# Strassen slots in the first FFN as well, and the S5 tables made in its first part and kept in DRAM

## Chip, cores and metric

The kernel runs on one core of a Trainium2 chip. The metric is the time of one launch on the device in microseconds (us); below, a number without a unit is in us. TensorE (PE in the profile) does matrix products, VectorE (DVE) and ScalarE (ACT) elementwise work, GpSimd (POOL) elementwise work too, and SyncE (SP) issues the DMAs.

## What is computed

One layer of a decoder that mixes three kinds of sequence layer, in fp32, for 512 prompt tokens and 32 sample tokens (8 sequences of 4) that share the weights, T = 544 tokens in all:

```python
x = x + 0.5 * rmsnorm(swiglu(rmsnorm(x, norm_g[0]), w1, w3, w2), norm_g[1])
mo, st = mixer(rmsnorm(x, norm_g[2]), w_in, ...)
x = x + rmsnorm(mo, norm_g[3])
x = x + 0.5 * rmsnorm(swiglu(rmsnorm(x, norm_g[4]), w1, w3, w2), norm_g[5])

def swiglu(x, w1, w3, w2):
    return (silu(x @ w1) * (x @ w3)) @ w2
```

D_MODEL is 1024 (8 tiles of 128), D_FF 2816 (22 hidden tiles of 128). The mixer projects x to 25 units of 128 columns, feeds four mLSTM heads, 16 groups of an S5 state space layer and a short convolution, and projects back by W_out. The S5 layer needs tables that depend on parameters alone: sines and magnitudes of the angles (`er`, `ei`, `magt`), powers of the state matrix times B and times C (`vst`, `ca`), turned powers of B (`vin`) and the taps of the short range (`kt`).

## The kernel before, in words

**Products.** Each fp32 product is made as three on TensorE in a rounded fp32 format: hi x hi, hi x lo and lo x hi. For a weight unit SP loads 128 x 1024 numbers into one of two buffers `raw` (`load`, L565), ScalarE casts them to `wh` (`split`, L706 to L710), and VectorE subtracts to `wl` (`lo_part`, L1352 to L1354). TensorE then runs `unit` (L2576 to L2585): 8 tiles x 3 products x 2 halves of 272 tokens. Every unit is named by a running number u, and its ring buffer is u % 2.

**First FFN (L2702 on TensorE).** The 22 hidden tiles come in `PARTS = (8, 8, 6)`. For each tile two up units (W1, W3), 96 matmuls, then 8 down units over the tiles of the part, added into y by VectorE (`down_evac`, L1377 to L1383). In the last part the first four down units are whole and the other four are done by halves of the tokens (`half_units`, L2590 to L2610), so that sums of squares over y (`post_sums`, L2617), their spread to all partitions (`post_spread`, L2622) and the entry into the next stage (`enter`, L2679) can follow the first half while the second is made. The weights of these four have buffers of their own, cast at L716 and subtracted at L1360.

**Second FFN (L2804 on TensorE).** `PARTS2 = (5, 6, 6, 5)`. Part 0 is plain. For the others each tile is a slot of seven products `p1` to `p7` (`product`, L2751) by Strassen's scheme in Winograd's form: 2 x 2 blocks of the weights by 2 x 2 blocks of x, 7 x 4 x 3 = 84 matmuls where a plain tile has 96. A slot's two weight units come together as `pair`; VectorE forms sums of quarters (`sum_13`, `sum_2`, `sum_4`, L1445 to L1467), ScalarE casts them (`hi_g` L812, `hi_12` L821, `hi_3` L828, `hi_a22` L835, `hi_4` L844) and VectorE subtracts (`low`, L1469 to L1472). Partial results are kept by ScalarE in between (`keep_p1` L856, `keep_p5` L863, `keep_u2` L870). The forms of x, four base and three combined, are made once in part 0's down units from the normalised x (`normed`, `form_sums`, `hi_form`, `hi_base`, `lo_form`, L1547); `down_copy` (L896) takes part 0's y out. At a part's end the first two down units are mixed with the last slot's `p4`; unit 2 uses the PSUM banks of unit 0, and so waits until that is copied out. With parts of 6 tiles the down units read weights of 768 columns, with 5 of 640. The end (`boundary(2)`) is like the first FFN's, with the sums of squares at L1711 to L1731.

**S5 tables.** VectorE works out scalars between units of the first FFN's parts (`s5_scalars`, L1919 to L1948), GpSimd the angles (L2424 to L2445), ScalarE their sines in part 1 (`angles`, L732 to L735), GpSimd the powers of C and then of B (`powers`, L2492 to L2504, from L2506), TensorE turns the powers of B and makes the taps between parts 1 and 2 (`s5_tables`, L2872, 44 small matmuls and transposes), ScalarE copies the result out (`tables`, L737). GpSimd tells others with `signal`, a memset that raises a semaphore (L2419). All these tables stay in SBUF until the mixer.

**Order.** Every engine's instructions are in the order of its own Python function (`_(spe)`, `_(act)`, `_(dve)`, `_(pool)`, `_(pe)`), with semaphores between the engines; nothing reorders them. SP issues a load when the cast and subtraction of the unit two before it have ended.

## Time and profile before

| | us |
|---|---|
| median of 3 runs | 1067.16 (1066.69 to 1067.69) |
| the profiled execution: its time | 1065.74 |
| the profiled execution: its span | 1064.0 |
| busy in the span: TensorE, VectorE, ScalarE, GpSimd | 1051.5, 633.5, 415.7, 95.5 |
| granted TensorE clock, mean | 1.000 |

The span is what the profiler recorded from first to last instruction; the profiled execution took 1.7 us more than its span, and 1.4 less than the median. A mean clock of 1.000 is the full 2.4 GHz throughout.

### The profile page before, as it was taken

To read this page: it belongs to the slowest core of one execution; us is meant where nothing else is said; L and a number is where in the kernel's file an instruction comes from. 1 tells how busy PE (TensorE), PEld (TensorE's weight loads), DVE (VectorE), ACT (ScalarE), POOL (GpSimd) and SP (SyncE) were. 2 spreads that over 40 slices of the span, in tenths; PEclk is the share of its full clock that TensorE was granted. 3 is DMA by queue.
4 is the path that set the end of the run, shared out by engine and by line. 5 is a ranking of instruction groups with operands and counts; after the bars stand their busy time and mean duration, and the time that the engine had idled before them with its cause. 6 is when DMAs were issued, how large, how long until landed. Compare 5 with 4: busy or idle time off the path is not lost.

```text
span 1064.0 us, 21160 instructions
## 1 busy us (share of the span) xinstructions
PE 1051.5 (99%) x8741; PEld 1038.0 (98%) x8741; DVE 633.5 (60%) x1083; ACT 415.7 (39%) x652; POOL 95.5 (9%) x169
## 2 busy tenths in 40 slices
PE   8999999999999999999999999999999999999997
PEld 7999999999999999999999999999999999999997
DVE  6444533433333348797457776978587558557746
ACT  5322214222122244431255643535455235424542
POOL 0000624930000000070000000000000000000000
PEclk9999999999999999999999999999999999999999
DMA  7223222232322241122421116023332232323122
GB/s 253 91 79 95 83 83 96 79 99 79 95 80 83 73 121 65 60 72 92 159 84 61 60 61 228 23 89 132 107 113 88 78 111 91 109 61 106 39 75 85
DMA packets 31508, 99.39 MB, mean 93 GB/s; under 512 B 3780, under 2 KB 6212, under 8 KB 31304
## 3 DMA queue, kind: packets, MB, share of 16 engines
q1 hardware_dynamic: 31432, 98.33, 28.4%
q8 instruction: 54, 0.88, 0.3%
q14 instruction: 22, 0.18, 0.1%
HBM read 93.58 MB, written 4.74 MB: 92 GB/s over the span
## 4 chain that ended last, share of the span: by engine, by line
PE 94%; DMA 2%; DVE 2%; ACT 1%; issue 1%; SPq 0%; DVEq 0%; ACTq 0%
PE ps L2585 50%; PE ps L2751 17%; PE ps L2820 10%; PE ps L2610 4%; PE ps L2679 3%; PE ps L3180 2%; DMA raw<-w 1%; PE ps L2697 1%; PE ps L2617 1%; PE ps L2622 1%; DMA x<-xT 1%; PE ps L3004 0%; DMA raw<-win 0%; PE ps L2963 0%; PE ps L3095 0%
## 5 line engine op out<-in xcount | busy, mean ns | idle before, releaser
L1354 DVE TENSOR_TENSOR wl<-raw,wh 128x1024 fp32r<-128x1024 f32 (+2 forms) x119 | 138.3, 1162 | 238.9 <-ACT wh L710 238.1
L710 ACT CAST wh<-raw 128x1024 fp32r<-128x1024 f32 (+2 forms) x119 | 116.7, 981 | 305.1 <-PE ps L2585 256.4
L2585 PE MATMUL ps<-xh,wh 128*128 128x272 f32 x1072 | 223.4, 290 | 1.0 <-DVE k L2009 1.0
L2585 PE MATMUL ps<-xl,wh 128*128 128x272 f32 x1072 | 221.3, 288 | 0.0
L2585 PE MATMUL ps<-xh,wl 128*128 128x272 f32 x1072 | 221.2, 288 | 0.0
L2585 PEld LDWEIGHTS ps<-xh,wh 128*128 128x128 f32 x1072 | 168.1, 188 | 2.1 <-issue 1.4
L2585 PEld LDWEIGHTS ps<-xl,wh 128*128 128x128 f32 x1072 | 168.5, 189 | 0.0
L2585 PEld LDWEIGHTS ps<-xh,wl 128*128 128x128 f32 x1072 | 167.7, 189 | 0.0
L2820 PE MATMUL ps<-hh,wh 128*128 128x272 f32 x312 | 64.8, 289 | 0.9 <-DVE wl L1354 0.9
L2820 PE MATMUL ps<-hl,wh 128*128 128x272 f32 x312 | 64.6, 288 | 0.0
L2820 PE MATMUL ps<-hh,wl 128*128 128x272 f32 x312 | 64.4, 287 | 0.0
L2585 PE MATMUL ps<-hh,wh 128*128 128x272 f32 x304 | 63.2, 289 | 0.3 <-DVE hl L1375 0.3
L2585 PE MATMUL ps<-hl,wh 128*128 128x272 f32 x304 | 62.7, 287 | 0.0
L2585 PE MATMUL ps<-hh,wl 128*128 128x272 f32 x304 | 62.7, 287 | 0.0
L725 ACT CAST hh<-dve_t 128x544 fp32r<-128x544 f32 (+1 forms) x44 | 28.5, 648 | 70.7 <-DVE dve_t L1373 42.9
L2820 PEld LDWEIGHTS ps<-hh,wh 128*128 128x128 f32 x312 | 48.7, 188 | 1.1 <-DVE wl L1354 1.1
L2820 PEld LDWEIGHTS ps<-hl,wh 128*128 128x128 f32 x312 | 49.2, 188 | 0.0
L2820 PEld LDWEIGHTS ps<-hh,wl 128*128 128x128 f32 x312 | 48.8, 188 | 0.0
L2585 PEld LDWEIGHTS ps<-hl,wh 128*128 128x128 f32 x304 | 47.9, 188 | 0.0
L2585 PEld LDWEIGHTS ps<-hh,wh 128*128 128x128 f32 x304 | 47.5, 188 | 0.5 <-DVE hl L1375 0.5
L2585 PEld LDWEIGHTS ps<-hh,wl 128*128 128x128 f32 x304 | 47.5, 188 | 0.0
L2751 PE MATMUL ps<-base_lo,wh 128*128 128x272 f32 x136 | 39.4, 290 | 0.0
(574 smaller groups left out, 2262.9 us busy)
## 6 DMA issues: line engine op xcount, KB each, us to landing
raw<-w SPq DMA_DIRECT2D x68, 512.0 KB, 3.6
pair<-w SPq DMA_DIRECT2D x34, 512.0 KB, 4.5
raw<-win SPq DMA_DIRECT2D x25, 512.0 KB, 3.7
raw<-w SPq DMA_DIRECT2D x24, 384.0 KB, 3.1
raw<-w SPq DMA_DIRECT2D x16, 320.0 KB, 2.9
...
```

The lines of the kernel that those rows point to most:

```text
L710: nc.scalar.copy(wh[par][:, 0:cols], raw[par][:, 0:cols]).then_inc(hi_done, 1)
L725: nc.scalar.copy(hh[:, mi, :], dve_t[:, s]).then_inc(h_hi, 1)
L1354: V.tensor_tensor(wl[par][:, 0:cols], raw[par][:, 0:cols], wh[par][:, 0:cols].bitcast(F32), ALU.subtract).then_inc(split_done, 1)
L2585: last = mm(ps[:, bank + s, 0:HALF], w[:, kk * P:(kk + 1) * P], a[:, kk, s * HALF:(s + 1) * HALF], start=(kk == 0 and i == 0), stop=(kk == ...
L2610: ins = mm(ps[:, banks[i], 0:HALF], w[:, kk * P:(kk + 1) * P], a[:, c], start=(kk == 0 and j == 0), stop=(kk == n - 1 and j == 2))
L2617: ins = mm(ps[:, bank, at + n:at + n + 1], src[:, s * HALF + lo:s * HALF + lo + P], ones, start=True, stop=True)
L2622: return mm(ps[:, bank, at:at + w], stat[:, S_R + n:S_R + n + 1].to_broadcast([P, P]), ident[:, P - w:P], start=True, stop=True)
L2679: ins = mm(ps[:, enter_bank(b, c) + s, 0:HALF], w[:, kk * P:(kk + 1) * P], a[:, kk, part(s)], start=(kk == 0 and j == 0), stop=(kk == KD - ...
L2697: ins = mm(ps[:, 2 * c + s, 0:HALF], w[c][:, kk * P:(kk + 1) * P], a[:, kk, part(s)], start=(kk == 0 and i == 0), stop=(kk == KD - 1 and i ...
L2751: ins = mm(ps[:, bank, 0:HALF], a[:, cut], f[:, kk], start=(first and kk == 0 and i == 0), stop=(kk == KH - 1 and i == 2), skip_group_chec ...
L2820: ins = mm(ps[:, down_set(p) + 2 * (m % 2) + s, 0:HALF], w[:, kk * P:(kk + 1) * P], a[:, kk, part(s)], start=(kk == 0 and i == 0), stop=(k ...
L3180: ins = mm(ps[:, 2 * ((m + 1) % 2) + s, 0:HALF], w[(OUT_BASE + m) % 2][:, kk * P:(kk + 1) * P], a[:, s * HALF:(s + 1) * HALF], start=(firs ...
```

## The change

- The first FFN gets parts `PARTS1 = (8, 5, 5, 4)`: 8 plain tiles in part 0, then 14 tiles as Strassen slots. The functions for slots, forms and part ends take the FFN's number and serve both. Units of the first FFN fall from 68 to 48, since a slot's weights are loaded as pairs.
- Before, only SiLU's input was scaled by the token's 1/rms in the first FFN; the other factor's was left to the norm behind it, with its eps scaled to match (`S_EV`). Now `scaled` puts it in (VectorE, one more operation for each plain tile) and `S_EV` is gone. `normed` makes the normalised x, 8 operations, at tiles 5 and 6 of part 0.
- The S5 scalars are all made by the third tile; the two groups of sines come at tiles 4 and 5. GpSimd makes the powers of B ahead of those of C and signals four times. TensorE turns the powers of B (`s5_turns`) ahead of down unit 2 of part 0 and makes the taps (`s5_taps`) ahead of unit 6. The last form is made behind down unit 7, and slot 0's casts of S4 and A22 behind it.
- The tables' space is used by slots and forms in between: SP stores the tables to DRAM in part 0 (`tables_out`) and brings them back (`tables_in`) at the end of the first FFN's last part, two halves of 856 KB, and between the mixer's first units: parameters from `mix_g` on (759 KB), powers of B (786 KB), powers of C (1 MB), the rest. VectorE waits for the first four (`tab_in` 64) at step 4 of the mixer, TensorE for the others in `gate_turn`.
- At the end of the first FFN the casts of the down weights 4 to 7 wait for unit 3, and the sums of squares and the spread stand a little later among the half units. The last part has 4 tiles, so its down weights have 512 columns for 768. In the part ends, with n tiles, min(8 - n, n - 1) tiles of unit 1 come ahead of unit 0's last.

The diff, cut to its core:

```diff
-PARTS = (8, 8, 6)
+PARTS1 = (8, 5, 5, 4)
 PARTS2 = (5, 6, 6, 5)
-assert sum(PARTS) == FT and sum(PARTS2) == FT and PARTS2[-1] <= PARTS[-1]
-NG = sum(PARTS2[1:])
+PARTS = (PARTS1, PARTS2)
+PLAIN = (PARTS1[0], PARTS2[0])
+HMAX = max(PARTS1 + PARTS2)
...
+STAGE_AT = (0, FT - PLAIN[0])
...
-FFN_UNITS = 2 * FT + KD * len(PARTS)
+FFN_UNITS = 2 * PLAIN[0] + KD * len(PARTS1)
...
+            def tables_out(m):
+
+                if m == 1:
+                    spe.wait_ge(f_ready, 1)
+                    spe.dma_start(tab_rows[:, 0:NTAB - 256], tabs[:, 0:NTAB - 256]).then_inc(tab_out, 16)
+                if m == 5:
+                    spe.wait_ge(tab_evac, 1)
+                    spe.dma_start(vin_rows[:, 0:1024], vin_new[0][:]).then_inc(vin_out, 16)
+                    spe.dma_start(vin_rows[:, 1024:1536], vin_new[1][:]).then_inc(vin_out, 16)
+                    spe.dma_start(cb_rows, cb_part).then_inc(vin_out, 16)
+                if m == 7:
+                    spe.wait_ge(f_ready, 4)
+                    spe.dma_start(ca_rows, ca_flat(can)).then_inc(ca_out, 16)
+                    spe.wait_ge(tab_evac, 2)
+                    spe.dma_start(tab_rows[:, NTAB - 256:NTAB], ktn[:]).then_inc(ca_out, 16)
+
+            def tables_in(i):
+
+                if i == 0:
+                    spe.wait_ge(tab_out, 16)
+                    spe.wait_ge(ca_out, 32)
+                    spe.wait_ge(vin_out, 48)
+                    spe.wait_ge(a22_lo, STAGE_AT[1])
+                    spe.wait_ge(g_lo, STAGE_AT[1])
+                    spe.dma_start(tabs[:, 0:NTAB // 2], tab_rows[:, 0:NTAB // 2]).then_inc(tab_in, 16)
+                if i == 1:
+                    spe.dma_start(tabs[:, NTAB // 2:], tab_rows[:, NTAB // 2:]).then_inc(tab_in, 16)
+                if i == 2:
+                    spe.wait_ge(p3_done, STAGE_AT[1])
+                    spe.dma_start(prm[:, PRM["mix_g"][1]:], A["prm"][:, PRM["mix_g"][1]:]).then_inc(tab_in, 16)
+                if i == 3:
+                    spe.wait_ge(p7_done, STAGE_AT[1])
+                    spe.dma_start(vin[:].rearrange("p l h r c -> p (l h r c)"), vin_rows).then_inc(tab_in, 16)
+                if i == 4:
+                    spe.wait_ge(p4_done, STAGE_AT[1])
+                    spe.dma_start(ca_flat(ca), ca_rows).then_inc(late_in, 16)
+                if i == 5:
+                    spe.dma_start(cb_part, cb_rows).then_inc(late_in, 16)
+                    spe.dma_start(cst2[:], A["cst2"]).then_inc(late_in, 16)
...
+                    for m in range(2, KD):
+                        if p == 0 and f == 0:
+                            tables_out(m - 1)
+                            if m == 4:
+                                load_pair(0)
+                        down(m)
+                        if p == len(PARTS1) - 1 and f == 0 and m in (5, 7):
+                            tables_in((m - 5) // 2)
...
                 load(u, u % 2, A["win"][i])
+                if i < 2:
+                    tables_in(2 + i)
+                if i in (4, 5):
+                    tables_in(i)
...
+            def plain_end_1(down):
+
+                hi_base(0, 0, xn[:, 0, 0])
+                hi_base(0, 1, xn[:, 1, 0])
+                hi_form(0, 1, form_hi_t[:, 2], form_t3[:], 1.0)
+                down(2)
+                down_copy(0, 0)
+                hi_base(0, 2, xn[:, 1, 1])
+                down(3)
+                down_copy(0, 1)
+                table_v()
+                hi_form(0, 2, form_hi_t[:, 0], xn[:, 0, 1], 1.0)
+                hi_form(0, 3, form_hi_t[:, 1], form_t24[:], -1.0)
+                down(4)
+                down_copy(0, 2)
+                down(5)
+                down_copy(0, 3)
+                down(6)
+                down_copy(0, 4)
+                down(7)
+                table_k()
+                act.wait_ge(f_ready, 4)
+                hi_form(0, 4, form_hi_t[:, 3], form_t24[:], 1.0)
+                down_copy(0, 5)
+                hi_3(0)
+                hi_g(0)
+                down_copy(0, 6)
+                hi_12(0)
+                down_copy(0, 7)
+                hi_4(0)
+                hi_a22(0)
...
+                        if f == 0:
+                            for t in range(3, n):
+                                up_split(2 * t + 2) if t < n - 1 else down(0)
+                                silu(f, t)
+                                up_split(2 * t + 3) if t < n - 1 else down(1)
+                                hidden_hi(hb + t, t % 2, t)
+                                if t in (4, 5):
+                                    angles(t - 4)
+                            plain_end_1(down)
...
-                split_to(u1 + 4, w[0][0], u1 + 2 if b == 0 else u1 + 4, cols)
-                split_to(u1 + 5, w[1][0], u1 + 2 if b == 0 else u1 + 4, cols)
+                split_to(u1 + 4, w[0][0], u1 + 4, cols)
+                split_to(u1 + 5, w[1][0], u1 + 4, cols)
...
+            def plain_1(down):
+
+                lo_to(2, third_w[0])
+                sum_squares(0)
+                lo_to(3, fourth_w)
+                s5_scalars(0)
+                up_lo(0, 4)
+                input_scale(0)
+                dve.wait_ge(r_copied, 1)
+                up_first(0, 0)
+                scaled(0, 0)
+                gated(0, 0)
+                up_first(0, 1)
+                hidden_lo(0, 0, 0)
+                up_lo(0, 5)
+                scaled(0, 1)
+                gated(0, 1)
+                hidden_lo(1, 1, 1)
+                up_lo(0, 6)
+                up_first(0, 2)
+                s5_scalars(1)
+                up_lo(0, 7)
+                scaled(0, 2)
+                gated(0, 2)
+                hidden_lo(2, 0, 2)
+                s5_scalars(2)
+                for t in range(3, PLAIN[0]):
+                    last = t == PLAIN[0] - 1
+                    down(0) if last else up_lo(0, 2 * t + 2)
+                    up_first(0, t)
+                    scaled(0, t)
+                    down(1) if last else up_lo(0, 2 * t + 3)
+                    gated(0, t)
+                    hidden_lo(t, t % 2, t)
+                    if t in (5, 6):
+                        for kk in range(4 * (t - 5), 4 * (t - 4)):
+                            normed(0, kk)
+                dve.wait_ge(tab_out, 16)
+                form_sums(0, 0)
+                form_sums(0, 1)
+                lo_form(0, 0, base_lo_t[:, 0], xn[:, 0, 0], base_hi_t[:, 0], 1.0)
+                lo_form(0, 1, base_lo_t[:, 1], xn[:, 1, 0], base_hi_t[:, 1], 1.0)
+                lo_form(0, 2, form_lo_t[2][:], form_t3[:], form_hi_t[:, 2], 1.0)
+                down(2)
+                lo_form(0, 3, base_lo_t[:, 2], xn[:, 1, 1], base_hi_t[:, 2], 1.0)
+                dve.wait_ge(f_ready, 2)
+                form_sums(0, 2)
+                down(3)
+                lo_form(0, 4, form_lo_t[0][:], xn[:, 0, 1], form_hi_t[:, 0], 1.0)
+                lo_form(0, 5, form_lo_t[1][:], form_t24[:], form_hi_t[:, 1], -1.0)
+                form_sums(0, 3)
+                down(4)
+                down(5)
+                sum_13(0)
+                sum_2(0)
+                down(6)
+                sum_4(0)
+                down(7)
+                lo_3(0)
+                lo_g(0)
+                lo_12(0)
+                dve.wait_ge(unit_used, down_unit(0, 0, KD - 1) + 3)
+                lo_form(0, 6, form_lo_t[3][:], form_t24[:], form_hi_t[:, 3], 1.0)
+                lo_4(0)
+                lo_a22(0)
...
+                    dve.wait_ge(tab_in, 64)
...
-            for n in range(SUB):
-                src = [cbd[:, r] if n == 0 else ca[:, n - 1, r] for r in range(2)]
-                powers([ca[:, n, r] for r in range(2)], src, True)
             for n in range(SUB - 1):
                 src = [bst[:, r] if n == 0 else vst[:, n - 1, r] for r in range(2)]
                 powers([vst[:, n, r] for r in range(2)], src, False)
             signal(f_ready)
+            for n in range(SUB):
+                src = [cbd[:, r] if n == 0 else can[:, n - 1, r] for r in range(2)]
+                powers([can[:, n, r] for r in range(2)], src, True)
+                if n >= SUB - 2:
+                    signal(f_ready)
...
-                        if (i, kk) == ((5, 1) if b == 0 else (4, n - 2)):
+                        if (i, kk) == ((5, 2) if b == 0 else (4, n - 2)):
                             post_sums(b, 0)
-                        if (i, kk) == ((5, 4) if b == 0 else (5, 2)):
+                        if (i, kk) == ((6, 1) if b == 0 else (5, 2)):
...
-                        down(1, range(0, 8 - n))
+                        ahead = min(8 - n, n - 1)
+                        down(1, range(0, ahead))
                         down(0, range(n - 1, n))
-                        down(1, range(8 - n, n))
-                    whole = p < len(PARTS2) - 1
+                        down(1, range(ahead, n))
+                    whole = p < len(PARTS1) - 1
...
+                        if f == 0 and p == 0:
+                            if m == 2:
+                                s5_turns()
+                            if m == 6:
+                                s5_taps()
...
+            def s5_turns():
+
+                pe.wait_ge(f_ready, 2)
+                pe.wait_ge(cst_in, 16)
                 for n in range(SUB - 1):
                     for half in range(2):
                         for r in range(2):
                             at = (2 * half + r) * P
-                            nc.tensor.transpose(ps[:, 4 + n, at:at + P],
-                                                vst[:, n, r, 4 * half:4 * half + 4].rearrange("p j c -> p (j c)"), ident)
+                            ins = nc.tensor.transpose(ps[:, n, at:at + P],
+                                                      vst[:, n, r, 4 * half:4 * half + 4].rearrange("p j c -> p (j c)"), ident)
+                ins.then_inc(tab_done, 1)
+
+            def s5_taps():
+
+                pe.wait_ge(f_ready, 3)
```

How the order changes at three places. The names are tiles of SBUF: `raw`, `pair` loaded weights, `wh` cast weights, `sums` sums of quarters, `s3`, `s_hi`, `a22` cast sums and quarters, `ps` PSUM.

GpSimd, where the powers of C end and those of B begin; before:

```order
L2497 TENSOR_TENSOR ang<-ca,s5p 128x256
L2498 TENSOR_TENSOR ang<-ca,s5p 128x256
L2500 TENSOR_TENSOR ca<-ang 128x256
L2501 TENSOR_TENSOR ang<-ca,s5p 128x256
L2502 TENSOR_TENSOR ang<-ca,s5p 128x256
L2504 TENSOR_TENSOR ca<-ang 128x256
L2497 TENSOR_TENSOR ang<-bst,s5p 128x256
L2498 TENSOR_TENSOR ang<-bst,s5p 128x256
L2500 TENSOR_TENSOR vst<-ang 128x256
```

and now, from the start of the powers:

```order
L2530 TENSOR_SCALAR cbd<-prm 64x8x16 x2
L2600 TENSOR_TENSOR ptmp<-bst,s5p 128x256
L2601 TENSOR_TENSOR ptmp<-bst,s5p 128x256
L2603 TENSOR_TENSOR vst<-ptmp 128x256
...
L2607 TENSOR_TENSOR vst<-ptmp 128x256
L2523 MEMSET stat 128x1
L2600 TENSOR_TENSOR ptmp<-cbd,s5p 128x256
L2601 TENSOR_TENSOR ptmp<-cbd,s5p 128x256
L2603 TENSOR_TENSOR can<-ptmp 128x256
```

The 18 operations for the powers of B have moved ahead of the 24 for those of C, and a signal (the memset) stands between them.

ScalarE at the entry into the first Strassen part; before, in the second FFN, which is the only place with one:

```order
L812 CAST wh_55<-pair_149 128x1024
L896 COPY y<-ps 128x544
L821 CAST wh_54<-sums 128x1024
L896 COPY y<-ps 128x544
L856 COPY dve_t<-ps 128x272
L828 CAST s3b_hi<-sums 128x512
L863 COPY act_t<-ps 128x272
```

and now, in the first FFN:

```order
L855 CAST wh_54<-pair_152 128x1024
L947 COPY y<-ps 128x544
L864 CAST wh_55<-sums 128x1024
L947 COPY y<-ps 128x544
L892 CAST s_hi<-sums 128x512
L883 CAST a22a_hi<-pair_152 128x512
L904 COPY dve_t<-ps 128x272
L874 CAST s3b_hi<-sums 128x512
L911 COPY act_t<-ps 128x272
```

Two casts, of S4 and A22 of slot 0, stand between the last copy of y and the copy of the first product; in the second FFN they come earlier.

SP at the end of the first FFN; before, the last pass of the loop over down units and the first loads of the mixer (ISA, REGISTER_ALU and branches belong to the loop):

```order
L568 DMA raw_52<-w_0 128x768
L567 REGISTER_ALU
L568 ISA
L568 DMA raw_53<-w_0 128x768
L613 REGISTER_ALU
L613 COMPARE_AND_BRANCH
L568 DMA raw_52<-win 128x1024
L568 DMA raw_53<-win 128x1024
```

and now:

```order
L616 DMA raw_52<-w_0 128x512
L616 DMA raw_53<-w_0 128x512
L660 DMA tabs<-tab_rows 128x1672
L616 DMA raw_52<-w_0 128x512
L616 DMA raw_53<-w_0 128x512
L662 DMA tabs<-tab_rows 128x1672
L616 DMA raw_52<-win 128x1024
L665 DMA prm<-prm 128x1482
L616 DMA raw_53<-win 128x1024
L668 DMA vin<-vin_rows 128x1536
L616 DMA raw_52<-win 128x1024
```

Four reloads of tables and parameters stand in the queue of the weight loads.

## Rows read from the trace of the kernel before

**Rows 1.** Page, busy time of each engine: us, share of the span, instructions.

```profile
PE 1051.5 (99%) x8741; PEld 1038.0 (98%) x8741; DVE 633.5 (60%) x1083; ACT 415.7 (39%) x652; POOL 95.5 (9%) x169
```

**Rows 2.** Chain that ended last, in order of time: start, us, what.

```profile
302.08 72.42 PE ps L2585 x576
...
766.26 61.81 PE ps L2751 x492
831.85 33.92 PE ps L2820 x270
...
1018.82 1.52 PE ps L2751 x12
```

**Rows 3.** Timeline at part ends: start, us, engine, line, operation [idle before <-releaser].

```profile
374.32 0.41 PE L2585 MATMUL ps<-hh,wh 128*128 128x272 f32 x2
...
837.47 0.72 DVE L1383 TENSOR_TENSOR y<-ps,y 128x544 f32<-128x544 f32 x1
...
1026.53 0.49 PE L2820 MATMUL ps<-hh,wh 128*128 128x272 f32 x2 [0.90 <-DVE wl L1354]
...
1027.76 0.82 DVE L1354 TENSOR_TENSOR wl<-raw,wh 128x640 fp32r<-128x640 f32 x1 [1.34 <-ACT wh L710]
```

**Rows 4.** Chain, end of the first FFN and entry to the mixer, 385 to 437.

```profile
385.04 0.97 DVE wl L1354
...
405.30 0.83 PE ps L2617 x6
...
413.30 2.26 PE ps L2679 x18
...
437.46 1.23 PE ps L2617 x12
```

**Rows 5.** Timeline of VectorE at 115, of ScalarE at 86, 119 and 174.

```profile
114.99 0.20 DVE L1948 RECIPROCAL s5p<-s5p 128x8 f32<-128x8 f32 x1
...
86.34 0.65 ACT L725 CAST hh<-dve_t 128x544 f32 x1 [2.02 <-DVE dve_t L1373]
...
119.37 1.05 ACT L710 CAST wh<-raw 128x1024 fp32r<-128x1024 f32 x1 [4.98 <-PE ps L2585]
...
174.02 0.64 ACT L735 ACTIVATE er<-er 128x516 f32<-128x516 f32 x1
```

**Rows 6.** Timeline of GpSimd, and of VectorE at 192.

```profile
138.95 2.14 POOL L2445 TENSOR_TENSOR angd<-ang 128x516 f32<-128x516 f32 x1
...
188.09 0.62 POOL L2497 TENSOR_TENSOR ang<-cbd,s5p 128x256 f32<-128x256 f32 x1
...
192.83 1.60 POOL L2498 TENSOR_TENSOR ang<-ca,s5p 128x256 f32<-128x256 f32 x1
...
207.95 0.98 POOL L2497 TENSOR_TENSOR ang<-bst,s5p 128x256 f32<-128x256 f32 x1
...
223.09 0.10 POOL L2419 MEMSET stat<- 128x1 f32 x1
...
192.62 1.34 DVE L1354 TENSOR_TENSOR wl<-raw,wh 128x1024 fp32r<-128x1024 f32 x1 [4.14 <-ACT wh L710]
```

**Rows 7.** Timeline of ScalarE and VectorE, entry into part 1 of the second FFN.

```profile
769.34 0.39 ACT L856 COPY dve_t<-ps 128x272 f32<-128x272 f32 x1 [1.42 <-PE ps L2751]
...
767.44 1.23 DVE L1472 TENSOR_TENSOR wl<-sums,wh 128x1024 fp32r<-128x1024 f32 x1 [2.55 <-ACT wh L821]
...
745.98 1.29 DVE L1547 SCALAR_TENSOR_TENSOR base_lo<-xn,base_hi 128x1088 fp32r<-128x1088 f32 x1 [0.68 <-ACT base_hi L890]
```

**Rows 8.** Page, DMA issues: out<-in, count, KB each, median us to landing.

```profile
raw<-w SPq DMA_DIRECT2D x24, 384.0 KB, 3.1
```

**Rows 9.** Windows: stretch, sum, busy time by engine, PEclk, DMA share, GB/s.

```profile
658.00:664.00 6.00, 6.00 (x52) 6.00 (x51) 3.85 (x9) 1.06 (x3) 0.00 (x0) 1.00 1.04 407
```

**Rows 10.** Timeline of VectorE, the mixer's first operand and its sums of squares.

```profile
410.90 0.49 DVE L1791 SCALAR_TENSOR_TENSOR xl<-x,prm,xh 128x272 fp32r<-128x272 f32 x1
...
435.49 1.55 DVE L1711 TENSOR_TENSOR acc<-acc,dve_t 128x544 f32<-128x544 f32 x2
```

846 lines of the change are left out of this document (374 added, 472 removed).

## The prediction

> **What bounds the kernel now.** I read the page first, then the chain of work that ended last in order of time, then the waits, then each engine's timeline around the places that the change touches. TensorE is busy 99% of a 1064.0 us span [rows 1], so a part of the kernel is worth what it holds TensorE for, and every wait that is not under a matmul is paid in full. The chain shows what one matmul of 272 columns costs: 492 of the second FFN's product slots fill 61.81 us and 576 of the first FFN's plain ones 72.42 us [rows 2], 125.6 and 125.7 ns each, so both forms run without a gap. Gaps lie elsewhere. In the second FFN's last part (n = 5) TensorE waits for VectorE before unit 2 [rows 3]. At the end of the first FFN the chain leaves TensorE for the weight buffers: load, cast, subtraction, load again, down to the sum of squares L2617, for which TensorE already waits a little [rows 4]. Whatever shortens TensorE's work ahead of that chain gains nothing there.
>
> **What is removed.** A plain hidden tile takes 96 matmuls (two units of 8 x 3 x 2), a product slot 84 (7 x 4 x 3). 14 of the first FFN's 22 tiles change form: 168 matmuls less, at 125.6 ns 21.1 us. The down projections keep their 1,056 matmuls whatever the parts are, and the 44 small matmuls and transposes of the S5 tables only move.
>
> **GpSimd and the third down unit (+2.6 us).** TensorE now turns the S5 powers before down unit 2 of part 0, and waits for GpSimd's second signal. It would come there when unit 1 ends, at 119.3 us, which is when ScalarE's cast for the next unit starts in the trace [rows 5]. GpSimd's parameters are ready about 60 us sooner than the 115.2 us of before [rows 5], since all the scalars are now done behind the third tile. Its angles took to 141.1 us, 26 us [rows 6], and would be ready near 82 us. The second set of three sines sits behind tile 5's cast, which ends at 87.0 us, and at 0.6 us each it makes that 88.8 [rows 5]. From the end of the sines (174.66) to the first power (188.09) GpSimd took 13.4 us, and three powers took 15.1 us, from 207.95 to 223.09 [rows 5, 6]. With the powers of B put first, the signal is due at 88.8 + 28.5 = 117.3 us, 2.0 us early. But those 28.5 us lay beside a light VectorE. The same multiply took 0.62 us alone and 1.60 us where it met VectorE's subtraction [rows 6]. In the new order VectorE does eight normalisations and three more scalings, and from about 112 us an unbroken row of seven operations of some 1.28 us that read two SBUF tensors. I reckon one GpSimd operation for each of those seven, at 1.35 us where 0.85 was the pace, and 2 us lost before: ready at 122.0, TensorE waits 2.6 us. The ends are 0 (no collisions beyond those of the trace) and 7 us (all nine operations left at 112 us take 1.60). A rule of the Trainium skill (SBUF — State Buffer, the two separate sides) speaks against this placement: VectorE with two SBUF inputs and GpSimd lock one pair of ports in turn, and the loser is blocked for the whole instruction. The trace agrees with the 1.60 us; taken at its word the rule gives the upper end, 7 us, and a total 4.4 us above mine.
>
> **Entry into part 1 (+2.1 us).** In the second FFN ScalarE casts the next sums and copies out unit 7; the first product's result is kept at 769.34, 3.1 us after the products begin at 766.26 [rows 2, 7]. In the first FFN the last form, 1.29 us on VectorE [rows 7], is made only after unit 7 has ended and lo_12 is done (767.44 + 1.23, so 2.4 us behind the entry): ready at 3.7. Behind it ScalarE has the cast of S4 and then of A22, both ahead of the copy of P1, which starts at 4.9 and not 3.1; P6 starts at 5.25 where it was due at 4.52. VectorE's next sum waits likewise, ScalarE's copy of P5 behind it, and P3 starts 1.1 us late again; P7 loses 0.3. Bounds: 0 (the casts hide) and 4 us.
>
> **Two more part ends (+1.9 us).** After P4 of a part's last slot TensorE has, in all, 6.8 us of down matmuls before unit 2 with n = 6, and 5.3 us with n = 5. Unit 2 also needs unit 0 copied out, as they share banks. With n = 6 that copy ends 6.3 us after P4 (831.85 to 838.19) [rows 2, 3]: hidden. With n = 5 VectorE does the same things, on 128 columns less: 6.2 us, so 0.9 us is open; the second FFN's tail shows this wait as a start 6.2 us after the end of P4 (1020.34 to 1026.53) [rows 2, 3]. Parts 1 and 2 of the first FFN have n = 5. Bounds 0 and 3 us.
>
> **The end of the first FFN (+12 us).** With n = 4 TensorE's work shrinks and the chain does not. Before, 288 down matmuls from 374.32 us [rows 3]; 168 taken off all that stands ahead puts the end of P4 of the last slot at 374.3 + 36.2 - 21.1 - 21.9 (the 174 matmuls left) = 367.5 us. The subtraction of unit 3 starts 7.4 us after P4 with n = 5 [rows 3]; with n = 4, 0.8 us less work ahead and three shorter operations, 6.4. From there to the sum of squares the old chain took 20.3 us (385.04 to 405.30) [rows 4]. In it two loads of 384 KB, 3.1 us each [rows 8], become 256 KB: 128 KB less is 0.3 us each at 407 GB/s, the most that the trace shows over 6 us [rows 9]. Three subtractions of 0.97 us for 768 columns lose a third, 0.3 each, two casts 0.25 each: 2.0 us less in all, 18.3. The sum would stand 24.7 us behind P4. TensorE's own work to that point is 3.8 + 6.0 + 8.3 = 18.1 us, so 6.6 us are open. Into the same queue SP now puts 1.6 MB of tables (856 KB each half) around the last loads, and 759 KB of parameters and 786 KB of B powers between the mixer's first units. At 407 GB/s one half and the parameters ahead of the second mixer unit are 4.0 us of transfer, of which the queue's idle time takes most: I take 1.5, between 0.6 and 4.0. The sum is then at 26.2. Behind it TensorE took 8.0 us to the entry at 413.30, 51 matmuls among them; now 30 are left, 5.4 us, but the first operand is ready only 6.1 us behind the sum (410.90 + 0.49) [rows 10]: 0.7 open. From there VectorE works without a break until 437.04, and TensorE, once 0.4 us behind it at 437.46 [rows 4, 10], is level: 0.3 us given back.
>
> **The sum.** Added waits ahead: 2.6 + 2.1 + 1.9 = 6.6, so P4 ends at 374.1 and the sum of squares stands at 374.1 + 26.2 = 400.3 us, for 405.30. With the 0.3, **5.3 us** are gained of 21.1. The reload waits in the mixer cost nothing: the parameters and tables are in some 30 us before VectorE asks for them. If the tail's cover failed, each further microsecond would show in full. The profiled execution took 1065.74 us, so the sum gives 1060.4; the median of the runs is 1.4 us higher, 1067.16, and would give 1061.9. I say **1061.0**.
>
> **Rivals.** (1) *The waits overlap.* Each was priced alone, and a late TensorE gives GpSimd, the queues and ScalarE time. If GpSimd is ready, the entry costs 0.7 and the tables nothing, 5.5 us come back: 1055. For it: the mean load of the queues in those stretches is low. Against: the tail's chain is serial. (2) *Transfers and ports at their upper ends*, 2.5 for the tables and 4.4 for GpSimd: 1066 to 1068, no change against 1067.16. (3) *Slower: GpSimd's chain stretches over all of VectorE's busy half.* Place: the wait before down unit 2; price: one for one. If each of its 28.5 us is stretched by half, the signal comes at 131.6 us and not 122.0, 9.6 us more: 1071. It decides from 5.3 + 2.1 us later than I say, so 129.4. For it: every collision in rows 6. Against: VectorE idles about half of that stretch and itself waits for the same signal. That the change would not do what it says has no case: 84 for 96 matmuls is fixed.
>
> **Numbers.** A measurement of this kernel tells 0.2%, 2.1 us, from no change: 1065.0 and 1069.3. Forecast as summed 0.55, rival 1 0.25, rival 2 0.12 (half of it within the 0.2%), rival 3 0.08. Faster takes the first two and a little of the third: 0.84; same 0.08; slower 0.08. The range for 8 in 10 reaches from a little beyond rival 1, with the lower bounds of the other costs, to the lower end of rival 2: 1052 to 1066.
>
> **What would show it.** Right: 125.6 ns per product matmul from about 161 us; a gap ahead of the first transposes at 119 us whose releaser is GpSimd; gaps at P6 and P3 of slot 0; one of about 0.9 us at unit 2 of parts 1 and 2; the largest between unit 3 and the entry to the mixer, ending in a weight load. Wrong: GpSimd's second signal before 119 us, TensorE without gaps in the last part, or slots slower than 10.6 us.

## The result, and the profile after

The kernel became slower: 1072.74 us median of 5 runs (1071.04 to 1076.05) for 1067.16 us, ratio 1.0053 with a 95% interval of 1.0032 to 1.0074. The forecast was 1061.0 in a range of 1052 to 1066. The profiled execution took 1071.07 us with a span of 1069.2.

The page of the changed kernel, busy time of each engine:

```profile
PE 1040.3 (97%) x8573; PEld 1024.5 (96%) x8573; DVE 729.9 (68%) x1212; ACT 465.6 (44%) x762; POOL 112.2 (10%) x172
```

Beside [rows 1] the 168 matmuls are gone, and TensorE is busy 11 us less in a span that is 5 us longer. So some 16 us of new idle time stand in it (1069.2 - 1040.3 for 1064.0 - 1051.5), and part of the busy time ran at a lower clock. The timeline of TensorE shows the larger idle places up to the mixer, each with what ended it (the number in the bracket is the idle time):

```profile
126.52 1.33 PE L2962 MATMUL ps<-cst,vst 128*128 128x128 f32 x5 [6.67 <-POOL stat L2523]
...
172.34 0.40 PE L2814 MATMUL ps<-form_hi,wh 128*128 128x272 f32 x1 [0.62 <-ACT dve_t L904]
...
175.03 0.36 PE L2814 MATMUL ps<-base_hi,s_hi 128*128 128x272 f32 x1 [0.91 <-ACT act_t L911]
...
230.70 0.49 PE L2895 MATMUL ps<-hh,wh 128*128 128x272 f32 x2 [0.90 <-DVE wl L1460]
...
387.64 0.49 PE L2895 MATMUL ps<-hh,wh 128*128 128x272 f32 x2 [1.41 <-DVE wl L1460]
...
399.41 0.36 PE L2716 MATMUL ps<-hh,dw_hi 128*128 128x272 f32 x1 [1.76 <-DVE y L1841]
...
409.04 0.83 PE L2723 MATMUL ps<-cst,acc 128*128 128x1 f32 x6 [2.60 <-DVE acc L1867]
```

Nearly every place is one that the prediction named: the wait for GpSimd, two gaps at the entry into the Strassen part, unit 2 at a part's end (the second part end, at 314.81, has the same 0.90 as the first), and the last part. Only the 1.41 at unit 2 of the last part had not been named. The first gap is far larger than it was priced, and it is the largest of all, where the forecast had the largest at the end. The chain in order of time, around the same places:

```profile
126.52 2.82 PE ps L2962 x12
...
382.18 3.30 PE ps L2895 x24
...
393.65 3.61 DMA raw<-w
...
398.66 6.00 DMA raw<-win
...
409.04 0.83 PE ps L2723 x6
409.87 1.99 PE ps L2716 x9
411.86 1.11 PE ps L2728 x6
...
442.46 1.23 PE ps L2723 x12
```

P4 (the last product) of the first FFN's last slot ends at 382.2, where the sum had 374.1. The first sums of squares (L2723) come 26.9 us behind it, forecast 26.2. The last row answers to the 437.46 of [rows 4]: 5.0 us later than before, and the span is 5.2 us longer. So next to nothing was lost or won behind the entry to the mixer.

Three rows of the chain are slow of themselves. The 12 transposes (L2962) take 2.82 us. Nine down matmuls (L2716) take 1.99 us, 221 ns each and not 126, and the spread (L2728) takes 1.11, where it takes 0.57 later. The windows show why (stretch, its length, busy time of TensorE, its weight loads, VectorE, ScalarE and GpSimd, then granted clock, DMA share, GB/s):

```profile
120.00:130.00 10.00, 3.48 (x16) 3.49 (x17) 7.63 (x5) 2.12 (x3) 9.56 (x9) 0.67 0.16 52
...
400.00:404.00 4.00, 4.00 (x22) 4.00 (x22) 2.43 (x4) 1.38 (x2) 0.00 (x0) 0.60 1.03 422
404.00:408.00 4.00, 2.44 (x20) 2.22 (x18) 2.79 (x7) 1.81 (x3) 0.00 (x0) 1.00 0.75 302
408.00:412.00 4.00, 2.96 (x17) 2.96 (x18) 2.29 (x6) 1.57 (x3) 0.00 (x0) 0.75 0.43 133
```

and the first of them in the kernel before:

```profile
120.00:130.00 10.00, 10.00 (x82) 10.00 (x81) 4.83 (x4) 1.48 (x2) 9.37 (x13) 1.00 0.18 54
```

The granted clock, 1.00 in the same four stretches before, falls beside and behind each of these waits to a mean between the two levels, 1.2 and 2.4 GHz. Between 399.9 and 403.1 the matmuls start 227 ns apart, the rate of the lower level, and then again 126. The Trainium skill (TensorE: Matmul & The Clock Gate, Part 1) says that the half rate is what TensorE has unless its activity releases it. This trace agrees in direction: 0.67 in the stretch with the long wait, and 1.00 in 404 to 408, behind matmuls without a gap.

### The profile page after: what moved, and what is told of

It is laid out like the page before. It is cut to its first block, busy times and chain, and to the rows that moved or that the text cites. A ratio compares the mean times of both kernels' runs of the same rounds, so it can differ in the third digit from the quotient of the medians.

```text
span 1069.2 us, 20779 instructions
## 1 busy us (share of the span) xinstructions
PE 1040.3 (97%) x8573; PEld 1024.5 (96%) x8573; DVE 729.9 (68%) x1212; ACT 465.6 (44%) x762; POOL 112.2 (10%) x172
## 3 DMA queue, kind: packets, MB, share of 16 engines
q8 instruction: 68, 1.11, 0.4%
## 4 chain that ended last, share of the span: by engine, by line
PE 88%; POOL 3%; DVE 3%; DMA 2%; ACT 2%; issue 1%; SPq 0%; DVEq 0%; ACTq 0%; POOLq 0%
PE ps L2814 30%; PE ps L2691 22%; PE ps L2895 20%; PE ps L2716 3%; PE ps L2785 3%; PE ps L3270 2%; PE ps L2803 1%; DMA raw<-w 1%; PE ps L2723 1%; PE ps L2728 1%; DMA raw<-win 1%; DVE wl L1460 1%; PE ps L3094 0%; ACT wh L804 0%; PE ps L3053 0%
## 5 line engine op out<-in xcount | busy, mean ns | idle before, releaser
L804 ACT CAST wh<-raw 128x1024 fp32r<-128x1024 f32 (+3 forms) x99 | 89.6, 905 | 202.5 <-PE ps L2691 107.1
L1460 DVE TENSOR_TENSOR wl<-raw,wh 128x1024 fp32r<-128x1024 f32 (+3 forms) x99 | 105.9, 1069 | 88.4 <-ACT wh L804 87.5
L2691 PE MATMUL ps<-xh,wh 128*128 128x272 f32 x624 | 130.5, 290 | 1.0 <-DVE k L2116 1.0
L2691 PE MATMUL ps<-xh,wl 128*128 128x272 f32 x624 | 129.1, 288 | 0.0
L2691 PE MATMUL ps<-xl,wh 128*128 128x272 f32 x624 | 128.7, 288 | 0.0
L2814 PE MATMUL ps<-form_hi,wh 128*128 128x272 f32 x248 | 71.7, 289 | 0.6 <-ACT dve_t L904 0.6
L2814 PE MATMUL ps<-base_hi,wl 128*128 128x272 f32 x248 | 71.6, 289 | 0.0
L2814 PE MATMUL ps<-form_lo,wh 128*128 128x272 f32 x248 | 71.6, 289 | 0.0
L2814 PE MATMUL ps<-form_hi,wl 128*128 128x272 f32 x248 | 71.5, 288 | 0.0
L2814 PE MATMUL ps<-base_hi,wh 128*128 128x272 f32 x248 | 71.1, 287 | 0.0
```

Of the source, the lines that this page charges most:

```text
L804: nc.scalar.copy(wh[par][:, 0:cols], raw[par][:, 0:cols]).then_inc(hi_done, 1)
L1460: V.tensor_tensor(wl[par][:, 0:cols], raw[par][:, 0:cols], wh[par][:, 0:cols].bitcast(F32), ALU.subtract).then_inc(split_done, 1)
L2691: last = mm(ps[:, bank + s, 0:HALF], w[:, kk * P:(kk + 1) * P], a[:, kk, s * HALF:(s + 1) * HALF], start=(kk == 0 and i == 0), stop=(kk == ...
L2814: ins = mm(ps[:, bank, 0:HALF], a[:, cut], f[:, kk], start=(first and kk == 0 and i == 0), stop=(kk == KH - 1 and i == 2), skip_group_chec ...
```

## The experiments

Each kernel is the changed one with the edit shown. P4 is the end of P4 of the last slot, "sums" the start of the first sums of squares, "mixer" the start of the sums that stand at 437.46 in [rows 4]; all are from the chains of the profiled executions, one for each kernel, while the ratio is of all runs, each kernel against the kernel before on the same chip. Where intervals of two ratios overlap, the two kernels' times are not told apart.

| kernel | P4 | sums | mixer | span | ratio to before, 95% interval |
|---|---|---|---|---|---|
| before | | 405.30 | 437.46 | 1064.0 | |
| changed | 382.18 | 409.04 | 442.46 | 1069.2 | 1.0053 (1.0032, 1.0074) |
| busy_wait | 380.51 | 408.08 | 442.39 | 1069.0 | 1.0035 (1.0022, 1.0047) |
| forms_wait | 384.50 | 412.22 | 446.51 | 1075.2 | 1.0070 (1.0054, 1.0085) |
| turns_later | 380.31 | 408.07 | 443.89 | 1071.9 | 1.0053 (1.0036, 1.0069) |
| turns_three | 377.05 | 403.66 | 437.97 | 1066.5 | 1.0007 (0.9995, 1.0019) |
| tables_late | 382.86 | 407.61 | 441.28 | 1069.2 | 1.0040 (1.0025, 1.0054) |
| tail_busy | 382.70 | 409.35 | 441.50 | 1068.1 | 1.0045 (1.0030, 1.0060) |
| entry_copy | 383.84 | 411.92 | 447.74 | 1076.5 | 1.0077 (1.0046, 1.0108) |
| last_five | 376.09 | 404.90 | 438.99 | 1067.5 | 1.0040 (1.0026, 1.0054) |
| last_six | 370.78 | 400.15 | 434.28 | 1061.2 | 0.9969 (0.9959, 0.9980) |
| six_late | 371.99 | 399.89 | 432.53 | 1060.9 | 0.9961 (0.9947, 0.9975) |
| six_turns | 365.83 | 393.73 | 426.64 | 1053.9 | 0.9900 (0.9883, 0.9916) |
| six_turns_busy | 366.26 | 394.15 | 426.80 | 1056.0 | 0.9902 (0.9885, 0.9918) |

**GpSimd's operations beside VectorE's** (forms_wait).

```diff
                 dve.wait_ge(tab_out, 16)
+                dve.wait_ge(f_ready, 2)
                 form_sums(0, 0)
```

> The changed kernel, in which VectorE waits for GpSimd's second signal ahead of all its work on the forms of x, and not behind seven operations of it. Theory: GpSimd's multiplies take 1.55 to 1.68 us each instead of 0.62 to 0.74 from 113.4 us on because VectorE's long operations with two SBUF inputs run beside them; with VectorE waiting they take the short time, and the signal comes near 119.5 us instead of 126.4. TensorE then turns the powers at 120 without a wait, but unit 2 waits for VectorE, which starts its row only then: its weights at about 127, so the kernel is not faster (1072 to 1075). Rival: GpSimd's operations are long of themselves at this point of its program; then the signal stays at 126.4.

GpSimd's timeline, first of the changed kernel, where VectorE works beside it:

```profile
113.42 1.55 POOL L2604 TENSOR_TENSOR ptmp<-vst,s5p 128x256 f32<-128x256 f32 x1
114.93 1.66 POOL L2605 TENSOR_TENSOR ptmp<-vst,s5p 128x256 f32<-128x256 f32 x1
116.67 1.67 POOL L2607 TENSOR_TENSOR vst<-ptmp 128x256 f32<-128x256 f32 x1
118.42 1.55 POOL L2600 TENSOR_TENSOR ptmp<-vst,s5p 128x256 f32<-128x256 f32 x1
```

and the same operations of forms_wait, where VectorE waits:

```profile
113.63 0.62 POOL L2605 TENSOR_TENSOR ptmp<-vst,s5p 128x256 f32<-128x256 f32 x1
114.20 0.62 POOL L2606 TENSOR_TENSOR ptmp<-vst,s5p 128x256 f32<-128x256 f32 x1
114.90 0.73 POOL L2608 TENSOR_TENSOR vst<-ptmp 128x256 f32<-128x256 f32 x1
...
119.93 0.10 POOL L2524 MEMSET stat<- 128x1 f32 x1
```

The signal comes at 119.9 us for 126.4, as expected. Nothing is won by it: VectorE's row, now behind the signal and beside the powers of C, is stretched there instead (one operation on the forms takes 1.6 to 1.7 us), and TensorE waits for the weights of unit 2, 8.45 us where it waited 6.67 for GpSimd. The stretching goes both ways, as VectorE's timeline of the changed kernel shows beside the same GpSimd operations:

```profile
119.41 1.70 DVE L1586 SCALAR_TENSOR_TENSOR form_lo<-form_t,form_hi 128x1088 fp32r<-128x1088 f32 x1
...
121.03 1.63 DVE L1460 TENSOR_TENSOR wl<-raw,wh 128x1024 fp32r<-128x1024 f32 x1
```

The first kind took 1.29 us without GpSimd [rows 7]. From 113.42 to 124.83 seven GpSimd operations start 1.63 us apart, one for each of VectorE's. The Trainium skill (SBUF — State Buffer, two separate sides) says that whichever of the two starts first has their shared ports for its whole instruction, while the other waits. This trace agrees that they take turns; the 1.63 us from one to the next are less than the 0.62 and 1.29 us that the two take alone, 1.91 together.

**The clock behind that wait** (busy_wait).

```diff
             def s5_turns():
 
+                pe.wait_ge(h_lo, PLAIN[0])
+                for i in range(54):
+                    mm(ps[:, 3, 0:HALF], hh[:, 0, 0:P], hh[:, 0, 0:HALF], start=True, stop=True)
                 pe.wait_ge(f_ready, 2)
```

> The changed kernel, with 54 matmuls of 272 columns that nobody reads put on TensorE ahead of its wait for GpSimd's second signal, about as long as the wait (6.8 us). Theory: the 12 transposes behind the wait take 213 ns each because TensorE was idle and its granted clock fell to half; with the wait filled they take about 107 ns, and the down matmuls behind them 126 from the first one: 1.7 us less to the end, 1071.0 for 1072.7. GpSimd's signal stays at 126.4 us. Rival: the transposes are slow of themselves at this place (their operands, their banks); then nothing changes, within 0.3 us.

The chain of busy_wait, at the wait and at the end:

```profile
119.85 6.77 PE ps L2958 x54
126.62 1.46 PE ps L2965 x12
...
396.42 7.30 DMA raw<-win
...
408.08 1.44 PE ps L2723 x6
```

The 12 transposes take 1.46 us for 2.82, with the granted clock at 1.00 from 120 to 134, and P4 ends 1.67 us sooner: the 1.7 us of half clock are shown. But the mixer starts only 0.07 us sooner. Of the 1.67, 0.96 are left at the sums, since the load of the mixer's second unit, issued 2.2 us sooner, takes 7.30 us for 6.00 beside the tables. The rest is lost behind them: the sums themselves now run at half clock, 1.44 us for 0.83. The ratio to before is 1.0035 for 1.0053, which is 1.9 us, and by the medians it is 1.3 us; that the intervals overlap leaves open whether anything came through.

**The turned powers one unit later** (turns_later, turns_three).

```diff
                 hi_base(0, 1, xn[:, 1, 0])
+                down(2)
                 hi_form(0, 1, form_hi_t[:, 2], form_t3[:], 1.0)
-                down(2)
...
                 lo_form(0, 0, base_lo_t[:, 0], xn[:, 0, 0], base_hi_t[:, 0], 1.0)
+                down(2)
                 lo_form(0, 1, base_lo_t[:, 1], xn[:, 1, 0], base_hi_t[:, 1], 1.0)
                 lo_form(0, 2, form_lo_t[2][:], form_t3[:], form_hi_t[:, 2], 1.0)
-                down(2)
                 lo_form(0, 3, base_lo_t[:, 2], xn[:, 1, 1], base_hi_t[:, 2], 1.0)
+                down(3)
                 dve.wait_ge(f_ready, 2)
                 form_sums(0, 2)
-                down(3)
...
-                            if m == 2:
+                            if m == 3:
                                 s5_turns()
```

> The changed kernel, with the turned powers of B asked for ahead of down unit 3 and not 2, and VectorE's subtractions for units 2 and 3 put ahead of forms and of its own wait for GpSimd. Theory: at unit 2 the cost is the wait for GpSimd (6.8 us) and the half clock behind it (1.7 us); unit 2 covers 6.0 us of it, and TensorE is left with under 1 us of waiting and a full clock: 7 to 8 us less, 1065.0. GpSimd's signal stays within 1 us of 126.4. Rival: VectorE's row of forms is the real bound (its subtraction for unit 2 ended only at 122.7), so units 3 and 4 wait for it in turn, and under 4 us come back: 1069 or more.

TensorE's timeline of turns_later:

```profile
127.97 1.53 PE L2962 MATMUL ps<-cst,vst 128*128 128x128 f32 x12 [1.64 <-POOL stat L2523]
...
138.35 0.82 PE L2895 MATMUL ps<-hh,wh 128*128 128x272 f32 x2 [2.82 <-DVE wl L1460]
```

The rival held: the wait for GpSimd shrank to 1.64 us, its signal came 1.5 us later, and 2.82 us moved to unit 4, whose cast and subtraction stood behind the turned powers on ScalarE and behind the forms on VectorE. P4 ends 1.9 us sooner, and the mixer's sums start 1.4 us later all the same. Half clock took part of the gain again, at unit 4 (first row) and over 18 matmuls at the mixer's entry (second row, from the chain), which take 2.37 us in the changed kernel:

```profile
134.00:142.00 8.00, 5.18 (x31) 4.96 (x30) 7.93 (x6) 2.05 (x3) 7.79 (x5) 0.79 0.38 103
```

```profile
421.29 3.90 PE ps L2785 x18
```

turns_three takes unit 4 forward as well:

```diff
                 down_copy(0, 1)
+                down(4)
                 table_v()
                 hi_form(0, 2, form_hi_t[:, 0], xn[:, 0, 1], 1.0)
                 hi_form(0, 3, form_hi_t[:, 1], form_t24[:], -1.0)
-                down(4)
...
                 form_sums(0, 2)
+                down(4)
                 lo_form(0, 4, form_lo_t[0][:], xn[:, 0, 1], form_hi_t[:, 0], 1.0)
                 lo_form(0, 5, form_lo_t[1][:], form_t24[:], form_hi_t[:, 1], -1.0)
                 form_sums(0, 3)
-                down(4)
```

> As turns_later, and ScalarE casts unit 4's weights ahead of the copy of the turned powers, VectorE subtracts them ahead of the forms behind GpSimd's signal. Theory: of turns_later's two waits (1.8 us for GpSimd, 3.0 us at unit 4 for VectorE's row) the second goes, and the Strassen part begins 4.9 us sooner than in the changed kernel. The end of the first FFN starts from there, so most of it reaches the end: 1067 to 1069, with up to 2 us lost to half clock as in turns_later. Rival: the wait moves on to unit 5 or to the copies of y, since VectorE's row is as long as before; then the Strassen part begins at most 3 us sooner.

P4 ends at 377.05, 5.1 us sooner than in the changed kernel (4.9 expected) and the mixer's sums start 4.5 us sooner. They are 0.5 us behind those of before, and the times of these two kernels can't be told apart. So about 5 us of the 8.4 that the wait and the half clock behind it made (6.7 and 1.7) were a matter of the order alone. Two waits for GpSimd, 1.64 and 1.29 us, are left.

**The reloads of the tables** (tables_late).

```diff
-                        if p == len(PARTS1) - 1 and f == 0 and m in (5, 7):
-                            tables_in((m - 5) // 2)
...
-                if i < 2:
-                    tables_in(2 + i)
+                if i == 2:
+                    tables_in(0)
+                if i == 3:
+                    tables_in(1)
+                    tables_in(2)
+                    tables_in(3)
```

> The changed kernel, with the two halves of the tables, the parameters and the powers of B reloaded behind the mixer's units 2 and 3 instead of among the last down weights. Theory: the reloads lengthen the chain of the end, 24.6 us from the end of P4 of the last slot to the first sums of squares where 26.9 stand now: 2.3 us less in all, 1070.4. Rival 1: the reloads are hidden and the time from P4 stays at 26.9 within 0.3 us. Rival 2: moved there, they make VectorE wait for the tables in the mixer, and the time rises.

From P4 to the sums it is 24.75 us for 26.86: the tables took 2.1 us, where the sum had 1.5. In the chain of tables_late the two loads are shorter:

```profile
394.16 2.97 DMA raw<-w
...
398.53 4.71 DMA raw<-win
```

The span stayed at 1069.2 all the same. 0.7 us went ahead of P4, where the edit changes nothing. The same wait for GpSimd (6.66 us) had a longer half clock behind it: windows of the changed kernel and of tables_late, and the chains of the two and of last_six (below) at down unit 6:

```profile
130.00:134.00 4.00, 4.00 (x34) 4.00 (x33) 2.08 (x2) 2.89 (x4) 3.76 (x5) 0.98 0.80 263
130.00:134.00 4.00, 4.00 (x27) 4.00 (x26) 2.24 (x2) 2.73 (x4) 3.77 (x6) 0.77 0.81 278
```

```profile
154.92 12.28 PE ps L2895 x96
155.60 12.28 PE ps L2897 x96
154.06 12.28 PE ps L2895 x96
```

So the P4 of one profiled execution is known only to within 0.7 to 0.9 us, whatever the edit. Another 0.3 us went between the sums and the mixer's, and 1.2 in the mixer, most of it in a stretch of 128 small matmuls of S5 (TensorE's timeline of tables_late):

```profile
514.77 1.15 PE L3063 MATMUL ps<-hsp,ca 128*32 128x128 f32 x33
516.96 0.75 PE L3063 MATMUL ps<-hsp,ca 128*32 128x128 f32 x20 [1.04 <-issue]
```

"issue" says that TensorE waited for nothing the profile shows. So it is not a wait for the tables, as the second rival had it.

**The clock at the end** (tail_busy).

```diff
+                    if (b, i) == (0, 2):
+                        for _ in range(14):
+                            mm(ps[:, 0, 0:HALF], hh[:, 0, 0:P], hh[:, 0, 0:HALF], start=True, stop=True)
                     if i in (0, 2):
                         pe.wait_ge(y_evac, y0 + 5 + i // 2)
...
+                        if (b, i, kk) == (0, 5, 2):
+                            for _ in range(22):
+                                mm(ps[:, 0, 0:HALF], hh[:, 0, 0:P], hh[:, 0, 0:HALF], start=True, stop=True)
```

> The changed kernel, with 14 matmuls that nobody reads ahead of the half unit whose wait was 1.9 us and 22 ahead of the first sums of squares, whose wait was 2.8 us. Theory: the half clock behind these waits costs 1.3 us on the path from the sums (9 matmuls and 3 for the spread) to the first operand of the mixer, since VectorE's work there waits for the spread; with a busy TensorE the step from the sums to the entry takes 6.1 us for 7.4, and the kernel is 1.3 us faster, 1071.4. Rival 1: the clock is full anyway by then, or the stretch is bound by VectorE: nothing changes. Rival 2: the unread matmuls end behind the wait and cost up to 1 us.

The chain of tail_busy:

```profile
409.35 0.83 PE ps L2729 x6
410.18 1.24 PE ps L2722 x9
411.41 0.59 PE ps L2734 x6
```

1.24 and 0.59 us stand where 1.99 and 1.11 stood, 1.3 us less, as expected, and it comes through: from P4 to the mixer's sums 58.8 us for 60.3. The span is 1.1 us shorter, and so is the median against that of before; the intervals of the ratios overlap. In the trace the clock of the end is part of the path.

**ScalarE's order at the entry** (entry_copy).

```diff
-                hi_4(0)
-                hi_a22(0)
...
                         keep_p1(j)
+                        if j == 0:
+                            hi_4(0)
+                            hi_a22(0)
```

> The changed kernel, with ScalarE's casts of S4 and A22 of slot 0 behind its copy of the first product and not ahead of it. Theory: the two gaps at the entry into the Strassen part (0.8 and 1.1 us) come from that order; with the copy first P6 starts on time, and VectorE's subtraction of S4 is the later one by some tenths: 1 us less of the 1.9, 1071.7. Rival: VectorE's row (the last form, then S4 and A22) sets both gaps, and the second grows by what the first loses.

The rival held, and more. TensorE's timeline and the windows of entry_copy:

```profile
175.43 0.36 PE L2815 MATMUL ps<-base_hi,s_hi 128*128 128x272 f32 x1 [1.81 <-ACT act_t L911]
```

```profile
170.00:174.00 4.00, 3.62 (x29) 3.40 (x27) 3.25 (x4) 1.53 (x3) 0.00 (x0) 1.00 0.00 0
174.00:178.00 4.00, 2.57 (x14) 2.60 (x15) 3.96 (x7) 3.62 (x7) 0.00 (x0) 0.78 0.94 318
```

The two gaps of 0.62 and 0.91 became one of 1.81, and beside this one the clock fell to 0.78 on the mean of 4 us, which the two short ones had not caused. P4 ends 1.7 us later; 0.4 of it stood ahead of the edit's place already, behind the wait for GpSimd. The rest of the loss, 3.6 us up to the mixer's sums, is at the end again, where the sums start 28.1 us behind P4, themselves at half clock. The four runs spread from 1070.8 to 1078.9 us and the profiled one is near the upper end. The interval of the ratio overlaps that of the changed kernel: the gain of 1 us that was expected is not seen, and a loss is not shown by the times.

**The size of the last part** (last_five, last_six, six_late). `PARTS1` is (8, 5, 4, 5), then (8, 4, 4, 6); six_late is last_six with the edit of tables_late.

> The changed kernel with parts of 8, 5, 4 and 5 tiles. Theory: between the parts with 4 (26.9 us from P4 to the sums, 8.8 of them open) and with 6 (29.4 us, 2.2 open): about half of the 8.0 us that six tiles gave, 4 us less than the changed kernel, 1068.5. Rival: most of it comes with the first tile, because the clock then stays full: 6 us or more.

> The changed kernel with parts of 8, 4, 4 and 6 tiles: the same number of slots and matmuls, the last part two tiles longer. Theory: with 4 tiles TensorE has only 18.1 us of work from P4 to the first sums of squares, for a chain of 26.9; with 6 it has 27.2 for a chain of about 31. Of 8.8 us open 3.6 stay, the half clock of 1.3 us goes, and two part ends with 4 tiles cost 0.5 us more each than with 5: 5.5 us less, 1067.2. Rival: the end is bound by something that grows with the tiles just as much (the weight loads), and under 2 us come back.

> Parts of 8, 4, 4 and 6 tiles and the reloads of the tables behind the mixer's units 2 and 3. Theory: with 6 tiles TensorE is near the chain's pace, so what the tables take from the last loads (1.3 us of the mixer's second unit) is what is left of its waits there (1.6 and 0.9 us); both shrink, 1.5 us less than with 6 tiles alone, 1062. Rival: as with 4 tiles, what is gained at the end comes back as a pause of 1.2 us in the mixer, and the total stays at 1063.5.

Up to the mixer's sums, 5 tiles gave 3.5 us and 6 gave 8.2, of which 0.8 and 0.9 stood at 155 us already, ahead of the edit's place. Of the whole time 4 and 5.5 us were expected. Against the kernel before on the same chip, the median is 5.6 us longer for the changed kernel, 4.4 longer for last_five and 3.0 shorter for last_six: 1.2 and 8.6 us won. So last_five missed its 4 us in the whole time, and its ratio is not told apart from the changed kernel's; 1.6 us of its profiled execution are the pause in the S5 matmuls, which the changed kernel does not have. From P4 to the first sums last_six takes 29.4 us, 2.5 more than with 4 tiles, for 9 us more work of TensorE. With the tables out of the way TensorE does not wait there any more, 27.9 us, and the mixer's sums come another 1.8 us sooner, though P4 ended 1.2 us later. In the span of six_late only 0.3 of it are left, because the pause in the S5 matmuls is there, 1.44 us.

**All together** (six_turns): (8, 4, 4, 6), tables_late and turns_three.

> Parts of 8, 4, 4 and 6 tiles, the tables reloaded behind the mixer's units 2 and 3, and the order of turns_three. Theory: with six tiles in the last part TensorE keeps what it gains ahead of it; 4 to 5 us less than six_late, 1058. Rival: the last part's chain of loads and casts becomes the bound again when TensorE comes sooner, and less than 2 us come through.

Windows of six_turns, from ahead of the first sums to the mixer:

```profile
388.00:394.00 6.00, 5.99 (x49) 5.77 (x47) 4.58 (x9) 3.04 (x5) 0.00 (x0) 1.00 0.69 264
394.00:400.00 6.00, 6.00 (x51) 6.00 (x51) 4.29 (x11) 1.73 (x5) 0.00 (x0) 1.00 1.01 416
400.00:406.00 6.00, 5.16 (x39) 4.72 (x39) 6.00 (x18) 2.96 (x7) 0.00 (x0) 1.00 0.77 315
```

TensorE is busy through the first sums, at a full clock, and what it gains ahead of P4 it keeps: 6.2 us sooner at P4 than six_late, 5.9 at the mixer. The span is 7.0 us shorter, as the pause is not there either. The median is 1056.21 us for 1066.36 of before on the same chip, ratio 0.9900 (0.9883, 0.9916). This version is 1% faster than the kernel before, and faster than the changed one. One more, with 14 unread matmuls ahead of the 1.6 us wait that is left for GpSimd:

> As six_turns, with 14 unread matmuls ahead of the wait for GpSimd's signal, which is 1.8 us there. Theory: in turns_later the clock was already at half over the 12 transposes behind that wait for only a part of them (1.54 us for 1.3), so 0.2 us are to be had and no more, 0.0 to 0.4 us less than six_turns. Rival: GpSimd's signal comes sooner there than I think, and the unread matmuls cost up to 1 us.

It measured 1057.16 us, ratio 0.9902 (0.9885, 0.9918), no difference in the ratio. The premise did not hold: in the timelines the 12 transposes take 1.53 us behind the idle wait of turns_later and behind the unread matmuls of busy_wait alike, and the clock was at 1.00 from 120 to 130 in both. A wait of 1.6 us had cost no clock there, so there was nothing to win.

## Why the prediction was wrong

- **What bounds the kernel** was read rightly: gaps count in full, and the end of the first FFN is a chain that TensorE does not set. So was the work removed, 168 matmuls. Their pace was a little off: the plain loop of before starts 2,142 matmuls in 268.46 us, 125.3 ns each, and the slots run at 51.26 / 408, 125.6. That is some 0.5 to 0.7 us over the first FFN, and another 0.5 us are lost in the first 21 us of the program (the products of the first stage end at 20.90 us for 20.45). There the first matmuls on x start 227 ns apart up to 10.7 us, and those of before 125.
- **The step that failed is GpSimd and the third down unit.** The order, the place, the engine and the mechanism were right; the price of a collision was not, nor that of the work ahead of it. The sum gave each of seven GpSimd operations 1.35 us and two more microseconds before. From 113.4 us on seven took 1.54 to 1.67, and the signal came at 126.4, not at 122.0. TensorE waited 6.7 us for 2.6. Of the 4.4 us that the signal came late, about 2.0 are the row of seven (1.63 us from one to the next, where the sum had 1.35). About 1.7 were lost ahead of it: the first power started at 105.6, 3.4 us later than the 102.2 that 88.8 and 13.4 make, and with 0.3 in the first powers that is 3.7 for the 2 allowed. The last 0.8 are a slip of the sum itself, as 117.3, seven times 0.5 and 2 make 122.8. The wait stood in the range given, near its upper end of 7, where the prediction also had the rule of the Trainium skill (SBUF — State Buffer, two separate sides). Rows 6 showed 1.60 for a collision, and it should have been used for all.
- **A term was missing: the clock.** The sum had every matmul at 125.6 ns, and so put the cost of a lower clock at nothing. Behind the long wait TensorE ran at half rate: 1.7 us (busy_wait). At the end of the FFN it was 1.3 us (tail_busy). The row of before that would have warned does not exist, as nothing there waits that long; but a bound could have been set, and was not.
- **Entry into part 1 and part ends**: 1.5 us of gaps in the timeline (2.3 with what runs slowly beside them) for 2.1, and two of 0.90 (1.06 by the starts of the matmuls) for 0.93. Right. The reason given for the entry, ScalarE's order, was only half of it, as entry_copy shows: VectorE's row is as late.
- **The end of the first FFN**: from P4 to the sums 26.9 us for 26.2, tables 2.1 for 1.5, then 7.4 to the mixer's first operand for 6.1, the clock. Right but for the clock. That four tiles in the last part cost this much was in the sum as 6.6 us of open time; last_six gave 8.2 us up to the mixer's sums, 0.9 of them ahead of the edit's place.
- **Sum**: P4 at 382.2 for 374.1. Of the 8.1 us 4.1 are the wait for GpSimd, 1.7 the clock behind it, about 1.2 the start and the pace, and 0.4 the entry and part ends; 0.7 are not placed. Then 0.7 and 1.3 at the end. With them a gain of 5.3 becomes a loss of 5.0, give or take 0.2.
- **Rivals.** The third named this mechanism and gave it 0.08, but only from a signal at 129.4 us on. It came at 126.4, and the kernel was slower all the same, since the clock and the other terms that were short lower the point from which it decides. Rival 2 had its term for GpSimd nearly in full (4.1 of 4.4 us) and 0.6 of its 2.5 for the tables, but no clock. Rival 1, waits that overlap, did not happen: a TensorE that came sooner lost part or all of it at the end, 1.6 of 1.7 us in busy_wait, 3.3 for 1.9 in turns_later, 0.6 of 5.1 in turns_three. In the first two the load of the mixer's second unit took 7.30 and 6.86 us for 6.00, and half clock fell on other matmuls of the path.

What stays open is the pause in the S5 matmuls. It stands in eight of the twelve experiments (0.95 us in turns_later, 1.04 in tables_late, 1.44 to 1.63 in six_late, entry_copy, turns_three, last_five and forms_wait, 2.01 in six_turns_busy), and not in before, the changed kernel, busy_wait, tail_busy, last_six or six_turns. No wait in the profile goes with it, and what sets it wasn't tried. It moves the span by as much as some of the edits, so these were judged at the mixer's sums, ahead of it. Nor is it shown what lowers the clock. In entry_copy one wait of 1.81 us did where two of 0.62 and 0.91 had not. But in turns_later TensorE waits 1.96 us up to 397.60, and the clock stays full:

```profile
396.00:400.00 4.00, 2.40 (x19) 2.43 (x20) 2.40 (x4) 0.75 (x2) 0.00 (x0) 1.00 0.87 312
```
